# A transformer step on eight cores: eight conditioning pieces moved from TensorE to row products, half of one gate on GpSimd and ScalarE

### Which function is being tuned?

```python
def ada_modulation(c, w, b):
    m = jax.nn.silu(c) @ w + b
    return jnp.split(m, 6, axis=-1)        # shift1, scale1, gate1, shift2, scale2, gate2
...
def sq_relu_ffn(h, w1, w2):
    return jnp.square(jax.nn.relu(h @ w1)) @ w2
...
    for i in range(DEPTH):
        ...
        x_p = x_p + gt1_p[:, None, :] * m_p
        x_s = x_s + gt1_s[:, None, :] * m_s
        f_p = sq_relu_ffn(modulated_norm(x_p, norm2_g[i], sh2_p, sc2_p), ffn_w1[i], ffn_w2[i])
        f_s = sq_relu_ffn(modulated_norm(x_s, norm2_g[i], sh2_s, sc2_s), ffn_w1[i], ffn_w2[i])
        x_p = x_p + gt2_p[:, None, :] * f_p
        x_s = x_s + gt2_s[:, None, :] * f_s
```

### What was edited?

The eight `ada` pieces among the latent and key tiles are gone from TensorE; what they made (shift and scale of the second half of layer 0) becomes row products. There are now 40 row pieces and 8 `ada` pieces, as many as before in all. Two of the 40, the second half of the first gate, are multiplied on GpSimd into an f32 tile and added up by ScalarE with an accumulating copy, one in each key tile; the other 38 stay on VectorE. The squares of the MLP move from VectorE to ScalarE. Two more wide buffers exist (`tables`, `kn_tok`), the scores' one moves. The second query projection writes bank 7 and waits for the first modulation rather than for a copy of the first query. The pieces' order and the row products' places are dealt anew.

```diff
-ADA_ATT = 2 * KT
+ADA_ATT = KT
...
+ROW_PARTS = [(0, _p) for _p in (GATE1, SCALE2, SHIFT2, GATE2)] + [(1, _p) for _p in (SCALE1, SHIFT1, GATE1, SCALE2, SHIFT2, GATE2)]
...
+GATE_BLOCKS = KT // 2
+POOL_PIECE = ROW_PIECES - GATE_BLOCKS // 2
...
+ROWS_BEHIND = {ADA_ATT - 1: (0, 1, 2, POOL_PIECE, POOL_PIECE + 1, 3, 4, 5, 6, 7, 8, 9), PIECE_WO0: (10,)}
+ROWS_BEHIND |= {PIECE_W1_0 + m // 2: (i,) for m, i in ((3, 11), (6, 12), (9, 13), (12, 14), (15, 15), (19, 16), (22, 17), (25, 18), (28, 19))}
+ROWS_BEHIND |= {PIECE_W1_0 + 15: (20, 21)}
+ROWS_BEHIND |= {PIECE_W2_0 + m: (i,) for m, i in ((1, 22), (3, 23), (5, 24), (7, 25), (8, 26), (9, 27), (11, 28), (13, 29))}
+ROWS_BEHIND |= {PIECE_CM + m: (i,) for m, i in ((0, 30), (2, 31), (6, 32), (7, 33))}
...
+WIDE_AT = {14: "tables", 20: "junk", 21: "cacheT", 22: "ckvT", 23: "cache", 26: "keys_2", 29: "keys_4", 30: "cqT", 33: "kn_tok",
+           34: "ckv_tok", 35: "probs", 36: "scores", 38: "o_lat"}
...
-PIECES_BEFORE_KN = KT + KN_SLOT0 - 2 - ADA_SLOT0 + RING - 1
+PIECES_BEFORE_KN = KT + RING
...
+            for n in range(2 * GATE_BLOCKS):
+                i, half, v = PIECES + POOL_PIECE + n // 4, n // 2 % 2, n % 2
+                if n % 4 == 0:
+                    pool.wait_ge(piece_in[HOME[i]], 16 * USE[i])
+                if n >= 2:
+                    pool.wait_ge(gate_summed, n - 1)
+                pool.tensor_tensor(gate_products[:, n % 2, :], homes[HOME[i]][:, half * D:(half + 1) * D], c_rows_first[:, :, v], ALU.mult
+                                   ).then_inc(gate_multiplied, 1)
...
+            def gate_sum(n):
+
+                act.wait_ge(gate_multiplied, n + 1)
+                act.activation(gate_products[:, n % 2, :], gate_products[:, n % 2, :], ACT.Copy, accum_out=gate_sums[:, n:n + 1]
+                               ).then_inc(gate_summed, 1)
...
                 kn_root(t)
-                ada_slot(KN_SLOT0 + t)
+                gate_sum(t)
...
             def relus(layer):
+                def square(m):
+                    u = layer * FT + m
+                    act.wait_ge(used, SCALED[f"w1_{layer}"] + m + 1)
+                    act.activation(hid[:, m, :], relu[:, u % 2, :], ACT.Square).then_inc(hid_ready, 1)
...
-            residual("wo0", PIECE_WO0, 1, 0, GATE1, 0, 1, (0, SHIFT2), [(KEY_ROWS + 29 + m, 1) for m in range(KT - 1)])
+            residual("wo0", PIECE_WO0, 1, 0, GATE1, 0, 1, (0, SHIFT2))
             own_inverse(0, rs_own)
-            hidden(0, [(KEY_ROWS + 36 + m - m // 8 - 1, 1) if m % 8 else None for m in range(FT)])
+            hidden(0, [(41 + m + m // 4, 2 if m % 4 == 3 else 1) for m in range(FT)])
             make_gain(2, 1, SCALE1)
-            row_products(76, 4)
-            residual("w2_0", PIECE_W2[0], 4, 0, GATE2, 1, 2, (1, SHIFT1), [(80 + 4 * m, 4) for m in range(7)])
+            row_products(81, 4)
+            residual("w2_0", PIECE_W2[0], 4, 0, GATE2, 1, 2, (1, SHIFT1), 0, [(85 + 5 * m, 5) for m in range(6)] + [(115, 3)])
...
-                    pe.wait_ge(qT_out, 1)
+                    pe.wait_ge(mod_ready, 1)
...
-                ada_slot(i)
                 if i in Q_PROJECT:
                     q_project(Q_PROJECT[i])
```

More of the change, by code:

```diff
@@ L62 @@
 PIECES = PIECE_W2[1] + 16
-ROW_BLOCKS = [GATE1 * KT + _b for _b in range(KT)] + [GATE2 * KT + _b for _b in range(KT)] + list(range(6 * KT, 12 * KT))
+ROW_PARTS = [(0, _p) for _p in (GATE1, SCALE2, SHIFT2, GATE2)] + [(1, _p) for _p in (SCALE1, SHIFT1, GATE1, SCALE2, SHIFT2, GATE2)]
+ROW_BLOCKS = [(6 * _l + _p) * KT + _b for _l, _p in ROW_PARTS for _b in range(KT)]
+GATE_BLOCKS = KT // 2
+ROW_BLOCKS = ROW_BLOCKS[:GATE_BLOCKS] + ROW_BLOCKS[2 * GATE_BLOCKS:] + ROW_BLOCKS[GATE_BLOCKS:2 * GATE_BLOCKS]
 ROW_PIECES = len(ROW_BLOCKS) // 2
-GATE_ROWS = {(0, GATE1): 2 * KT, (0, GATE2): 4 * KT, (1, GATE1): 4 * KT + 6 * KT, (1, GATE2): 4 * KT + 12 * KT}
+POOL_PIECE = ROW_PIECES - GATE_BLOCKS // 2
+ROWS_DONE = {_part: 2 * (KT * (_i + 1) - GATE_BLOCKS) for _i, _part in enumerate(ROW_PARTS)}
 KEY_ROWS = 12
[L72 to L76, removed]
+ROWS_BEHIND = {ADA_ATT - 1: (0, 1, 2, POOL_PIECE, POOL_PIECE + 1, 3, 4, 5, 6, 7, 8, 9), PIECE_WO0: (10,)}
[3 more added lines that the diff above has]
+ROWS_BEHIND |= {PIECE_CM + m: (i,) for m, i in ((0, 30), (2, 31), (6, 32), (7, 33))}
+ROWS_BEHIND |= {PIECE_W1[1] + 2 * m + 1: (34 + m,) for m in range(4)}
 BROUGHT = []
@@ L100 @@
     HOME[_n], BEFORE[_n], USE[_n] = _home, _last, _uses[_home]
-SCORES_LAST = [_n for _n in BROUGHT if HOME[_n] == RING + WIDE.index("scores")][-1]
+KN_TOK_LAST = [_n for _n in BROUGHT if HOME[_n] == RING + WIDE.index("kn_tok")][-1]
 FIRST = OWN + P
@@ L211, in build_program @@
     power, eps = new("power", [P, 1]), new("eps", [P, 1])
-    g_lat, gg, g_kn, g_qr = new("g_lat", [P, A_W]), new("gg", [P, 1]), new("g_kn", [P, 1]), new("g_qr", [P, DR])
-    cos, sin = new("cos", [P, PT + 1, DR]), new("sin", [P, PT + 1, DR])
+    gg, g_kn, g_qr = new("gg", [P, 1]), new("g_kn", [P, 1]), new("g_qr", [P, DR])
+    tables = region(8192)
+    cos, sin = at("cos", [P, PT + 1, DR], tables), at("sin", [P, PT + 1, DR], tables + 4 * (PT + 1) * DR)
+    g_lat = at("g_lat", [P, A_W], tables + 8 * (PT + 1) * DR)
     ss_lat, rs_lat = (new(f"{n}_lat", [P, PT + 1, 3]) for n in ("ss", "rs"))
@@ L222, in build_program @@
     inv_dummy = new("inv_dummy", [P, 1])
+    gate_sums = new("gate_sums", [P, 2 * GATE_BLOCKS])
     ckv_tok, kr_tok = new("ckv_tok", [P, PT + 1, KL]), new("kr_tok", [P, 4, 2 * DR])
@@ L361, in q_rows, with q_bank @@
         return slice(0, P) if s == 0 else slice(COLS * n, COLS * n + TS)
+    def q_bank(s, n):
+        return (2, 3, 6)[n] if s == 0 else 7
     def kr_slot(i):
@@ L383, in wait_used @@
                     sp.wait_ge(weights_used, half_done(n, 2))
+                elif n - PIECES >= POOL_PIECE:
+                    sp.wait_ge(gate_multiplied, 4 * (n - PIECES - POOL_PIECE + 1))
                 else:
@@ L401, in piece @@
                         sp.wait_ge(s_raw, 7)
-                    if WIDE_AT[place] == "scores":
+                    if WIDE_AT[place] == "tables":
+                        sp.wait_ge(kv_tok, len(LAT))
+                        sp.wait_ge(rope_tok, len(LAT))
+                        sp.wait_ge(q_ready, 2)
+                    if WIDE_AT[place] == "kn_tok":
                         sp.wait_ge(prT_raw, H + 1)
@@ L460, in _ @@
             sp.wait_ge(q_raw, 2)
+            sp.wait_ge(c_out, 16)
+            sp.dma_start(c_rows_first[:].rearrange("p n v -> p (n v)"), c_dram.partition_broadcast(P)).then_inc(c_first_in, 16)
             sp.wait_ge(lat_raw, len(LAT))
@@ L554, in _ @@
             key_norm(KN_NEW)
+            pool.wait_ge(c_first_in, 16)
+            pool.wait_ge(qT_raw, 2)
+            pool.wait_ge(krn_ready, len(LAT))
+            pool.wait_ge(rope_tok, len(LAT))
+            for n in range(2 * GATE_BLOCKS):
[6 more added lines that the diff above has]
+                                   ).then_inc(gate_multiplied, 1)
             pool.wait_ge(mix_in, 16)
@@ L628, in q_squares @@
                     rows, cols = q_rows(s, n), slice(512 * n, 512 * n + 512)
-                    act.activation(q_tok[rows, s, cols], psum[rows, 2 + n, :], ACT.Square, scale=DN ** -0.5)
+                    act.activation(q_tok[rows, s, cols], psum[rows, q_bank(s, n), :], ACT.Square, scale=DN ** -0.5)
                 rows = q_rows(s, 2)
-                act.activation(qr[rows], psum[rows, 6, :], ACT.Square, scale=DR ** -0.5).then_inc(q_sq, 1)
+                act.activation(qr[rows], psum[rows, q_bank(s, 2), :], ACT.Square, scale=DR ** -0.5).then_inc(q_sq, 1)
             def qT_copy(s):
@@ L709, in relus @@
                     through(ACT.Relu, f"w1_{layer}", m, relu[:, u % 2, :])
+                    if m >= 1:
+                        square(m - 1)
+                square(FT - 1)
             act.dma_start(cacheT_0[:, :, 0:2 * P], io["cacheT"][:, :, 0:2 * P]).then_inc(cacheT_0_in[0], 16)
@@ L733, in _ @@
             kn_squares(6)
-            ada_copy(0)
+            ada_copy()
             act.wait_ge(gain_ready, 1)
@@ L932, in q_norm @@
                     rows, hs, qn = q_half(s, n)
-                    raw = psum[rows, 2 + n, :].rearrange("p (h d) -> p h d", h=H // 2)
+                    raw = psum[rows, q_bank(s, n), :].rearrange("p (h d) -> p h d", h=H // 2)
                     dve.tensor_tensor(qn, raw, rs_q[rows, s, hs].unsqueeze(2).to_broadcast([r, H // 2, DN]), ALU.mult)
-                step.run(dve.tensor_tensor(rope, heads(psum[rope_rows, 6, :]),
+                step.run(dve.tensor_tensor(rope, heads(psum[rope_rows, q_bank(s, 2), :]),
                                            rs_q[rope_rows, s, H:].unsqueeze(2).to_broadcast([r, H, DR]), ALU.mult))
@@ L1012, in add_square, with residual @@
                 dve.tensor_tensor(xsq[:, 0, :], xsq[:, 0, :], xsq[:, m, :], ALU.add).then_inc(own_sum, 1)
-            def residual(stage, piece, halves, layer, part, stat=None, j=None, shift=None, rows=()):
```

(37 more changed lines are left out.)

108 lines of the change are left out of this document (36 added, 72 removed).

### Where does the old version spend its time?

One profiled execution on the slowest core, in us unless ns is written; L12 is line 12 of the kernel. 1 busy time (PEld: TensorE's weight loads), 2 busy tenths in 40 slices (PEclk: granted clock), 3 DMA queues, 4 the chain that ended last, 5 costly groups with the idle time before them and its releaser, 6 DMA issues.

```text
span 602.6 us, 9580 instructions; the slowest of 8 cores (598.6 to 602.6 us)
## 1 busy us (share of the span) xinstructions
PE 585.9 (97%) x3808; PEld 475.9 (79%) x3808; DVE 345.9 (57%) x731; ACT 173.5 (29%) x433; POOL 43.5 (7%) x80
## 2 busy tenths in 40 slices
PE   3999989999999899999999999999999999999998
PEld 1434445456555577799999999999999999999998
DVE  0542187555557778899877787876444488320000
ACT  1524263531334532223232310002543333220000
POOL 1541253111000000000000000000000000000000
PEclk9888878887689999999999999999999999999999
DMA  8969997276703397469999999999999999999000
GB/s 255 339 191 322 294 316 246 71 220 203 246 1 140 104 303 293 169 230 321 338 342 346 345 342 319 343 340 340 346 338 327 341 338 335 337 339 318 12 11 10
DMA packets 31835, 156.23 MB, mean 259 GB/s; under 512 B 5344, under 2 KB 12144, under 8 KB 14512
## 3 DMA queue, kind: packets, MB, share of 16 engines
q1 hardware_dynamic: 30944, 155.23, 76.9%
q10 hardware_dynamic: 848, 0.40, 0.3%
HBM read 154.78 MB, written 0.85 MB: 258 GB/s over the span
## 4 chain that ended last, share of the span: by engine, by line
PE 95%; ACT 2%; DMA 1%; DVE 1%; issue 1%; DVEq 0%; ACTq 0%
PE psum L1526 53%; PE psum L1381 11%; PE psum L1285 7%; PE psum L1499 5%; PE psum L1244 3%; PE psum L1333 2%; PE psum L1455 2%; DMA cacheT<-in_cacheT 1%; PE psum L1482 1%; PE psum L1406 1%; PE psum L1293 1%; PE psum L1466 1%; PE psum L1357 1%; PE psum L1283 1%; PE psum L1509 1%
## 5 line engine op out<-in xcount | busy, mean ns | idle before, releaser
L880 DVE CUSTOM_DVE_ANT_0 row_junk<-ring,c_rows,ada_b 128x1024 bf16<-128x1024 f32 x68 | 87.0, 1280 | 0.9
L1526 PE MATMUL psum<-hT,ring 128*128 128x146 f32 x544 | 70.2, 287 | 0.0
L1526 PEld LDWEIGHTS psum<-hT,ring 128*128 128x128 f32 x544 | 68.7, 189 | 0.2
L701 ACT ACTIVATE relu<-scaled 128x128 f32<-128x128 f32 (+1 forms) x128 | 38.2, 347 | 86.7 <-DVE scaled L1047 85.0
L1022 DVE SCALAR_TENSOR_TENSOR x<-psum,mod,x 128x128 f32<-128x128 f32 x64 | 15.7, 287 | 79.5 <-PE psum L1526 79.5
L1047 DVE TENSOR_TENSOR scaled<-psum,rs_own 128x146 f32<-128x146 f32 x80 | 24.8, 309 | 53.8 <-PE psum L1526 53.4
L1285 PE MATMUL psum<-w_in,xall 128*128 128x320 f32 (+1 forms) x144 | 49.8, 507 | 0.2 <-ACT xall L739 0.2
L1526 PE MATMUL psum<-hid,ring 128*128 128x144 f32 x384 | 47.9, 286 | 0.0
L1526 PEld LDWEIGHTS psum<-hid,ring 128*128 128x128 f32 x384 | 47.4, 190 | 0.0
L1381 PE MATMUL psum<-w_uk,cacheT 128*128 128x512 f32 x64 | 35.6, 712 | 9.1 <-DMA cacheT<-in_cacheT 9.1
L1285 PEld LDWEIGHTS psum<-w_in,xall 128*128 128x128 f32 (+1 forms) x144 | 29.2, 208 | 19.4 <-issue 7.4
(11 more groups left out here) (261 smaller groups left out, 1009.5 us busy)
## 6 DMA issues: line engine op xcount, KB each, us to landing
ring<-in_pieces SPq DMA_DIRECT2D x46, 1024.0 KB, 15.9
ring<-in_ada_rows SPq DMA_DIRECT2D x20, 1024.0 KB, 9.8
wide_cqT<-in_pieces SPq DMA_DIRECT2D x7, 1024.0 KB, 18.4
wide_cacheT<-in_pieces SPq DMA_DIRECT2D x6, 1024.0 KB, 18.0
wide_cache<-in_pieces SPq DMA_DIRECT2D x6, 1024.0 KB, 18.5
wide_keys<-in_pieces SPq DMA_DIRECT2D x5, 1024.0 KB, 16.2
wide_ckv_tok<-in_pieces SPq DMA_DIRECT2D x5, 1024.0 KB, 22.7
wide_o_lat<-in_pieces SPq DMA_DIRECT2D x5, 1024.0 KB, 18.5
```

The source lines that it names most:

```text
L701: ins = act.activation(out[:, c0:c1], t[:, c0:c1], func, bias=t[:, OWN + v:OWN + v + 1])
L880: dve.tensor_tensor_reduce(row_junk[:], homes[HOME[PIECES + i]][:, half * D:(half + 1) * D], vectors[:, :, v], 1.0, ada_b[:, block:block + 1],
L1526: mm = pe.matmul(bank_of(g, width), w[:, n % 8 * P:(n % 8 + 1) * P], operand[:, k, :], start=k == 0, stop=k == kt - 1)
```

### What were the times without the change?

| | before |
|---|---|
| time, median of 2 runs | 604.8 us (603.88 to 605.72) |
| the profiled execution: time, span | 604.63 us, 602.6 us |
| PE busy | 585.9 us, 97% |
| DVE busy | 345.9 us, 57% |
| ACT busy | 173.5 us, 29% |
| POOL busy | 43.5 us, 7% |
| chain that ended last | PE 95%, ACT 2%, DMA 1%, DVE 1%, issue 1% |
| mean granted TensorE clock | 0.945 |
| HBM read | 154.78 MB |

### Did it help?

New time over old: 1.0055, so slower.

The change did not make the kernel faster: its time is 1.0055 times that of the kernel before (95% interval 1.0035 to 1.0076), about 608 us where the kernel before takes 604.8. In many executions of either kernel, the profiled one of the kernel after among them, some cores ran at a lower granted clock than the others; these executions are left out of the ratio, and the rows of after are from cores 6 and 7, whose mean clock (0.947 and 0.945) is near that of before (0.948).

A forecast was written before the change was run, and what follows sets the result against it. The prediction took TensorE to bound the kernel almost everywhere. From 604.8 us it took 11.5 us saved on TensorE and added 2 us for the clock and 1 us for the queue: about 596 us, range 591 to 603.

The forecast's parts named there:

- The saving on TensorE, 11.5 us: Latent and key tiles: 64 products leave (10.8 us), four transposes (0.5 us), a shorter query wait (about 0.4 us); some 11.5 us.
- The removed wait for ScalarE's copy of the first query: Second query projection: no longer waits for ScalarE's copy, 1.6 us in the chain; adds about 0.4 us to the saving.
- The clock, 2 us: Stretch at clock 0.81: if full clock comes at a fixed time, some 10 us of work run slower, costing about 2 us.
- a key tile lasts over 5 us, so ScalarE should seldom wait: Key tiles: GpSimd needs some 3.7 us per product of 1024, a tile lasts over 5 us, so ScalarE seldom waits.
- The queue's lead, 1 us: DMA queue: eight more row pieces come behind the key tiles instead of `ada` pieces ahead, so its lead shrinks; 1 us.
- The rival that put the end at about 607 us: Around w2_0 and cm: queue's lead runs out, TensorE waits for four pieces at 3 us each; no separate chance given.
- VectorE in w1_0: w1_0: 12 more products, 15 us, less 32 squares of a third of a microsecond; VectorE nears full but keeps up.

The follow-up runs named there:

- last four runs: Changed kernel again (1.0036); kernel before (605.01 us); changed kernel with vectors first, half row pieces, GpSimd on 64 columns (0.9913); the same with row pieces whole (0.9951).
- first four runs: Changed kernel with vectors first (1.0072), row pieces 10 to 25 halved (1.0094), both (1.0022), GpSimd on 64 columns (1.0093); ratios to the kernel before.

### Why was the prediction wrong?

The forecast was 596 us, from 11.5 us saved on TensorE, 2 us given back by the clock and 1 us by the DMA queue; the measured ratio makes about 608 us, above the upper end of the range, 603. Where stages are given, core 7 stands for it, the slowest undisturbed core of the kernel after: 606.2 us against 599.3 us. Of these 6.9 us 2.9 are a longer wait for the first cached keys at the kernel's start, which the other undisturbed cores do not show.

- **The saving on TensorE, 11.5 us.** In the latent tiles it came: 86.9 us fell to 78.8. In the key tiles, where two of the eight pieces and four transposes were removed, 3 us were forecast, and the stage grew from 54.1 us to 55.1. TensorE did get 3 us less to do: at a granted clock of 0.81 throughout it was busy for 54.4 us instead of 57.4, with GpSimd cut to 64 columns, the vectors first and some row pieces halved. But it stood for 1.5 us in between, which the removed products had filled, so the stage took 55.9 us; with GpSimd at work as in the change it took 57.0, another 1.1. The rest is the clock. The removed wait for ScalarE's copy of the first query did go.
- **The clock, 2 us.** The mechanism was right. On core 7 the granted clock rose from 0.81 to 1.00 at 179 us before and at 181 us after, though the work was about 5 us ahead by then. The key tiles so had some 46 us at 0.81 instead of 39, which makes 1.4 us by an estimate from these figures.
- **GpSimd beside VectorE.** The step "a key tile lasts over 5 us, so ScalarE should seldom wait" looked at ScalarE alone. GpSimd was faster than forecast, 2.39 us for a product instead of 3.7, but while it ran VectorE stood: the key norms' copy took 5.21 us instead of 0.69, the twelve row products 2.06 us on average instead of 1.28. Where the key tiles ran at the full clock this cost 6.8 us (53.0 us, and 46.2 with GpSimd cut to 64 columns). At 0.81 for most of the stretch it cost about 1 us (55.1 on core 7, 54.3 with GpSimd cut and the vectors first), as TensorE was the slower one there. The Trainium skill's SBUF — State Buffer, section Who interferes with whom, says that a VectorE instruction with two SBUF inputs contends with a GpSimd instruction that reads SBUF, that a VectorE copy in a two-port mode contends with GpSimd too, and of that case that the one that issues second is blocked for the whole of the first one's instruction. The trace agrees, though no row shows in which mode the copy ran: it began 0.06 us after GpSimd's first product and ended 0.55 us after its second, and a row product that began 0.29 us after one of GpSimd's took 3.19 us.
- **The load that was left out.** The main cause of the measured outcome is a step that the prediction did not have, a cost put at nothing without a reason: the second load of the conditioning vectors. It stands in the same in-order queue behind three row pieces that wait for the twelfth row product, one such piece before. It landed at 214.2 us where VectorE was ready at 207.9, TensorE stood for 4.5 us, its mean granted clock over the next 5.4 us was 0.68, and attention took 56.4 us instead of 50.0: 6.4 us on core 7, and 4.6 us on average over the four undisturbed cores. With this load sent ahead of the three pieces attention took 50.0 us on all eight cores of a chip at the full clock; with GpSimd cut as well it took 50.0 us on all six cores whose clock ran as in the result. The cost hangs on the clock: where attention itself ran at 0.81, the wait was 0 to 1.1 us.
- **The queue's lead, 1 us.** The prediction named it and sized it too small: w2_0 and cm took 109.2 us instead of 104.2 on core 7, 105.2 on core 6. With 8 MB fewer behind the key tiles the waits went to zero on all cores of the run that halved those pieces alone. The rival that put the end at about 607 us came near the measured time by luck: it had TensorE wait 12 us for four pieces, and the queue took 5.0 us.
- **VectorE in w1_0** kept up as forecast: 64.3 us against 64.5, with VectorE busy for 35.96 of 40 us. The squares that left it had taken 0.30 us each.

That these three, the late vectors, the queue's lost lead and GpSimd's hold on VectorE, are the cause is shown by taking them away. Among the pairs of cores that kept the full clock the later core ended at 577.4 us in the kernel before and at 588.2 in the changed one; with the vectors loaded first at 581.9, with sixteen row pieces fetched by half at 583.1, with GpSimd cut to 64 columns at 581.9, with all three at 570.0. On a chip that grants most cores the mean clock of the result the changed kernel took 1.0036 times the time before (0.9967 to 1.0104), 0.9951 (0.9911 to 0.9991) with the vectors first and GpSimd cut, and 0.9913 (0.9863 to 0.9963) with the sixteen pieces halved as well; the 596 us forecast are 0.985. Cutting GpSimd's products and halving the pieces leave out part of the modulation, so these runs measure costs and are no better kernels. Each remedy was tried alone only on another chip than the changed kernel; the kernel before took the same at the full clock on both (576.7 and 577.4 us).

### What carries over to other kernels?

A piece of work that moves to another engine takes its loads along: write down, for the one in-order queue, what stands ahead of every load that something waits for, and when the buffer of each comes free. An engine that was idle is not free if a busy one stands while it works, so price what it makes the neighbour wait. Time that is taken from one engine comes back in part as standing time, if the work had covered a wait: 1.5 of 3 us here. And before a remedy is called useless, compare it with the kernel without it at the same clock: here each of three remedies left the ratio above 1, and yet each had brought 5 to 6 us at the full clock, and all three 18.

### What did the runs show of the hardware?

**Cores of a pair part ways.** In the kernel before neighbouring cores end within 2.2 us of each other in the profiled execution. In the changed kernel the gap is wider; spans of four cores of the run with the vectors first:

```profile
core 0: 578.3 us, clock 0.994
core 1: 584.0 us, clock 0.988
...
core 6: 577.0 us, clock 0.994
core 7: 584.8 us, clock 0.994
```

One of each pair ends 4.5 to 7.8 us before the other in that run, 8.7 to 10.9 us in the one with halved row pieces; 1.0 to 3.8 us and 0.1 to 5.4 us of this are there when the first latent tile begins. Over all executions, among pairs that kept the full clock, the later core ended 2.7 and 4.1 us after the earlier in the kernel before (73 and 24 pairs on two chips), 13.6 us in the changed kernel, 4.1 with the vectors first and 3.8 with all three remedies: what widens the gap is, for the most part, what the remedies take away. In the stages w2_0 and cm a core moved 328 to 344 GB/s where the DMA share was 1.00. The Trainium skill's HBM Reference, section Specifications (TRN2), says that the two cores of a pair share one memory domain's bandwidth and gives about 358 GB/s as each one's part. The rates lie just below that, but no run here had one core of a pair idle, and why one core of a pair gets ahead was not tried.

**The same kernel meets another clock on another chip, and not always the same on one chip.** The kernel before ran at a granted clock of 0.81 from 17 to 179 us on the chip of the result, and from 81 to 242 us, over most of attention, on that of the last four runs; there, with the vectors first and GpSimd cut, six cores had the stretch up to 177 to 179 us and two up to 242, and in the run with all three remedies two cores had none. On the chip of the first four runs the four changed kernels showed no such stretch (means 0.99), and the kernel before was 24 us faster there. What a saving or a new wait is worth depends on the stage that it falls in and on the clock there.
